# One-pass spreads, another order after the last projection, and a VectorE transpose in the inversion: a hybrid encoder block on one core

## The chip, the core and the metric

The kernel runs on one NeuronCore of a Trainium2 chip. The metric is device time in microseconds: the time of one execution on that core, as the median of the runs taken. A profile is one execution more, recorded by the hardware profiler; its trace has a row for each instruction of TensorE (PE, with its weight loads as PEld), VectorE (DVE), ScalarE (ACT) and GpSimd (POOL), and for the transfers that SyncE (SP) issues.

## The reference, cut to what matters

One layer works on 256 tokens of width 1024, all in float32. In short form:

```python
h = rmsnorm(x); p = h @ w_in                    # about 9500 columns, split below
# branch A, gated DeltaNet, 8 heads of 128:
qkv = silu(causal_conv4(p_qkv)); q, k = l2norm(q), l2norm(k)
gc  = cumsum(-exp(A_log) * softplus(a + dt_bias))            # per head, along time
m   = strict(k_beta @ k.T * exp(gc_i - gc_j)); T = inv(I + m)  # unit lower triangular
# branch B, RWKV-7, 16 heads of 64:
p   = p + (shift1(p) - p) * mu                               # r, k, v, xw, xa, xg
decay = exp(-exp(-softplus(-(w0 + tanh(xw) @ w2)) - 0.5))
kk  = l2norm(k * k_k);  o = rwkv7_scan(r, decay, k, v, kk, sigmoid(a0 + xa @ a2))
yB  = (groupnorm(o) * ln_w + ln_b + bonus) * (sigmoid(xg) @ g2)
x   = x + (sigmoid(gA) * (yA @ proj_a) + sigmoid(gB) * (yB @ proj_b)) @ w_out
x   = x + moe(rmsnorm(x))                                    # top 4 of 32 experts
out = rmsnorm(x)
```

Both recurrences are done in blocks of 128 tokens, so both need the inverse of unit triangular 128x128 matrices.

## The kernel before, in words

Work on TensorE runs in one written order, and each engine has its own program; semaphores join them. There is no planner: the order in the code is the order on the engine.

**Projection units.** The columns of `w_in` that feed the mixers come in 28 units of 256 columns (`UNITS`: k, q, v, then rk, r, rv, then gb). A unit is 48 products of 128x256. Each value is split into a rounded high part and the rest (fp32r, which takes one pass through the array), and a unit is high*high, high*low and low*high (L455 to L457). ScalarE makes the high part of the weights (L1037), GpSimd the low part (L1802), three units ahead. Behind each unit stand small jobs in plain fp32, whose products show as two records each: the 16 gate columns behind unit 0 (`gates`, L434), the 256 low-rank columns behind unit 1 (`low_rank`, L440), sums of squares, and from unit 14 on (`HEAD0`) one head of branch A at a time (`head`).

**Heads.** `head(h)` spreads the rows of cumulated decays (`RW`, 8 partitions, 512 columns, one row for each head) over 128 partitions by a product with a selector block of the constants (`spread`, L479), and makes k k^T and k q^T (L481). VectorE then adds and caps (`exponents`, L1391), ScalarE takes the exponential, and VectorE multiplies (`finish`: L1400 from SBUF to SBUF, L1401 from PSUM). PE may start head h when `finish` of head h-2 is done (`head_done`).

**Behind the last unit** PE makes for branch B, in this order: the cumulated decays, 16 products of 128 columns (L548), with 8 products of one column for the decay of the chunk between them (L550); VectorE scales those (`cc`, L1464); then 8 products that spread the inverse norms of kk over the partitions (L557, from `RN`, 16 partitions), which wait for `cc` because the last pair uses its bank; VectorE multiplies them in (`T1`, L1468); then `inverse(0)`.

**Inversion.** `inverse(v)` runs three times (branch A, then both halves of branch B), on 16 matrices in four groups g. It starts with `seed` (L571); at each of five levels PE makes W = M*G (`first_half`, L581), ScalarE copies it (L1175), PE makes G*W (`second_half`, L589), and VectorE writes the new cells by a mask (`copy_predicated`, L1489) and transposes the group (L1491), as both the matrix and its transpose are needed. At the last of them (`LEVELS - 2`, the join of the 32-blocks) PE makes the transpose too, by a second set of products (L592), and one `copy_predicated` takes both (L1487); `diagonal` (L1478) copies the result out. A corner step follows (L599, L606, L1500).

**The second norm.** The group norm of branch B is spread in the same way (L864, from `RV`), and VectorE makes from it the input of `proj_b` (L1624, L1629, L1618), on which the products of `branch` (L845 to L847) wait pair by pair.

**After the mixers** come `w_out`, the router, and 32 experts, whose weights SyncE streams, 12 MB for each expert, into four slots for gate and up and two for down; a slot is loaded again when PE has read it.

## Time and profile before

| | us |
|---|---|
| median of 3 runs (lowest, highest) | 1527.81 (1525.97, 1533.28) |
| the profiled execution | 1527.37 |
| its span, first to last instruction | 1525.6 |
| PE busy in it | 1447.5 |
| DVE, ACT, POOL busy in it | 533.6, 302.6, 174.7 |
| mean granted TensorE clock | 0.986 |

The profiled execution is 1.8 us longer than its span: that is what lies around the instructions. Sums below are made against 1527.37, which is 0.4 us under the median. A busy PE is not a PE at its peak, as the ends of its pipelined products are modelled; the step from the start of one product to the start of the next is the better measure.

### The profile page before, as it was taken

The page shows a single profiled execution, that of the slowest core. Times are in us where ns is not written, and L with a number is a line of the kernel's source. Part 1 is how long each engine was busy: PE and PEld are TensorE (multiplying, and loading weights), DVE is VectorE, ACT ScalarE, POOL GpSimd, SP SyncE. Part 2 cuts the span into 40 slices and gives each one's busy share as a digit, 9 for nine tenths or more (in the row PEclk, how much of TensorE's full clock was granted, in tenths as well). Part 3 has the DMA queues.
Part 4 walks back from the last instruction along what each step waited for, and adds up shares of the span by engine and source line. Part 5 has one row for each costly group of instructions (what it writes and reads, how often), then busy time and mean ns, then how long its engine had stood idle before and what let it go on. Part 6 is the DMA issues. An engine that isn't in the chain of part 4 may idle for free.

```text
span 1525.6 us, 23111 instructions
## 1 busy us (share of the span) xinstructions
PE 1447.5 (95%) x9908; PEld 827.8 (54%) x9908; DVE 533.6 (35%) x947; ACT 302.6 (20%) x482; POOL 174.7 (11%) x46
## 2 busy tenths in 40 slices
PE   9999999999999999999999999999999999999996
PEld 8998889998987873333333333333333333333332
DVE  4785726573713642222312222222212213122222
ACT  6575454341312320000100000010001001000101
POOL 5576530000002600000000000000000000000000
PEclk9999999999999889999999999999999999999999
DMA  8554330211028537999999999999999999999992
GB/s 264 166 164 140 112 111 3 71 43 30 30 76 305 203 128 310 429 427 427 427 430 427 427 426 429 429 427 426 428 429 428 427 427 429 429 427 426 429 428 117
DMA packets 78029, 461.83 MB, mean 303 GB/s; under 512 B 5425, under 2 KB 47921, under 8 KB 53266
## 3 DMA queue, kind: packets, MB, share of 16 engines
q1 hardware_dynamic: 77970, 460.95, 74.2%
q8 instruction: 49, 0.80, 0.2%
q14 instruction: 10, 0.08, 0.0%
HBM read 459.88 MB, written 1.05 MB: 302 GB/s over the span
## 4 chain that ended last, share of the span: by engine, by line
PE 50%; DMA 43%; DVE 5%; issue 1%; ACT 1%; POOL 0%; POOLq 0%; SPq 0%; DVEq 0%
DMA scr<-in_w_gate_up 42%; PE ps L950 12%; PE ps L641 5%; PE ps L455 4%; PE ps L456 3%; PE ps L457 3%; PE ps L980 3%; PE ps L581 2%; PE ps L589 2%; PE ps L957 1%; DVE scr L1570 1%; PE ps L481 1%; PE ps L479 1%; PE ps L925 1%; PE ps L571 0%
## 5 line engine op out<-in xcount | busy, mean ns | idle before, releaser
L950 PE MATMUL ps<-ring,arena 128*64 128x512 f32 x1536 | 344.1, 595 | 10.4 <-DMA ring<-in_w_gate_up 10.3
L950 PEld LDWEIGHTS ps<-ring,arena 128*64 128x64 f32 x1536 | 106.7, 137 | 231.1 <-issue 195.2
L980 PE MATMUL ps<-scr,arena 128*64 128x512 f32 x1024 | 226.8, 595 | 0.0
L1316 ACT ACTIVATE arena<-arena 128x512 f32<-128x512 f32 x32 | 20.2, 630 | 869.9 <-DVE arena L1750 869.9
L1750 DVE TENSOR_SCALAR arena<-ps 128x512 f32<-128x512 f32 x32 | 22.1, 692 | 442.5 <-PE ps L957 442.5
L980 PEld LDWEIGHTS ps<-scr,arena 128*64 128x64 f32 x1024 | 70.7, 137 | 152.2 <-issue 127.9
L950 PE MATMUL ps<-scr,arena 128*64 128x512 f32 x512 | 116.6, 597 | 31.4 <-DMA scr<-in_w_gate_up 31.4
L455 PE MATMUL ps<-scr_r 128*128 128x256 f32 x448 | 131.1, 293 | 1.9 <-DVE scr_r L1355 1.9
L1802 POOL TENSOR_TENSOR ring_r<-ring,scr_r 128x2048 fp32r<-128x2048 f32 x26 | 120.1, 4624 | 72.0 <-ACT scr_r L1037 71.9
L456 PE MATMUL ps<-scr_r 128*128 128x256 f32 x448 | 127.8, 285 | 0.0
L457 PE MATMUL ps<-scr_r,ring_r 128*128 128x256 f32 x448 | 127.7, 285 | 0.0
L1763 DVE COPY arena<-ps 64x512 f32<-64x512 f32 x64 | 44.1, 689 | 230.7 <-PE ps L980 230.3
L950 PEld LDWEIGHTS ps<-scr,arena 128*64 128x64 f32 x512 | 34.6, 136 | 112.2 <-issue 58.5
L455 PEld LDWEIGHTS ps<-scr_r 128*128 128x128 f32 x448 | 87.0, 194 | 5.5 <-issue 3.3
L456 PEld LDWEIGHTS ps<-scr_r 128*128 128x128 f32 x448 | 87.1, 194 | 0.4 <-issue 0.2
L457 PEld LDWEIGHTS ps<-scr_r,ring_r 128*128 128x128 f32 x448 | 87.0, 194 | 0.0
L641 PE MATMUL ps<-arena,ring 128*128 128x256 f32 x384 | 85.9, 380 | 0.0
L933 PEld LDWEIGHTS ps<-arena 128*128 128x128 f32 x544 | 63.3, 191 | 27.1 <-issue 26.2
L641 PEld LDWEIGHTS ps<-arena,ring 128*128 128x128 f32 x384 | 71.9, 190 | 10.3 <-issue 1.1
L925 PE MATMUL ps<-arena 128*128 128x512 f32 x136 | 69.2, 594 | 1.5 <-DVE arena L1763 1.5
L933 PE MATMUL ps<-arena 128*128 128x128 f32 x544 | 69.7, 281 | 0.1
L957 PE MATMUL ps<-arena,cst 1*64 1x512 f32 x256 | 61.8, 600 | 0.0
(364 smaller groups left out, 1668.0 us busy)
## 6 DMA issues: line engine op xcount, KB each, us to landing
ring<-in_w_gate_up SPq DMA_DIRECT2D x96, 2048.0 KB, 24.1
scr<-in_w_down SPq DMA_DIRECT2D x64, 2048.0 KB, 20.9
scr<-in_w_gate_up SPq DMA_DIRECT2D x32, 2048.0 KB, 25.9
ring<-in_w_in SPq DMA_DIRECT2D x37, 1024.0 KB, 5.2
ring<-in_proj_a SPq DMA_DIRECT2D x4, 1024.0 KB, 5.1
ring<-in_proj_b SPq DMA_DIRECT2D x2, 2048.0 KB, 8.0
ring<-in_w_out SPq DMA_DIRECT2D x2, 2048.0 KB, 11.6
cst<-in_consts SPq DMA_DIRECT2D x1, 1168.0 KB, 12.7
```

The costliest lines, as they stand in the source:

```text
L455: mm(out, wh, hTh[:, k, :], start=k == 0, stop=False)
L456: mm(out, wh, hTl[:, k, :], start=False, stop=False)
L457: ins = mm(out, wl, hTh[:, k, :], start=False, stop=k == KT - 1)
L581: ins = mm(cell(r, g, 0, q), M0[r, 4 * g + q, r], G[r, g, 0, q, :], start=True, stop=True)
L641: ins = mm(ps[:, bank, T * (n // 2):T * (n // 2 + 1)], uw[f % 2][:, k, P * (n // 2):P * (n // 2 + 1)], src[:, k, :], start=k == 0, stop=k ...
L925: ins = mm(ps[:, bank, :], PgT[:, par_, c, :], ysb[:, par_, 512 * n:512 * (n + 1)], start=False, stop=last, skip_group_check=True)
L933: ins = mm(ps[:, 7, P * k:P * (k + 1)], H2[:, c, P * kk:P * (kk + 1)], Psel[:, c, :], start=c == 0, stop=c == NT - 1)
L950: ins = mm(ps[s, 4 + n % 2, :], xgT[:, par_, k, 64 * q:64 * q + 64], gu_slot(k // 2)[:, 2048 * (k % 2) + 512 * n:2048 * (k % 2) + 512 * (n ...
L957: ins = mm(ps[s, 4 + n % 2, :], cst[0:1, K_ONE:K_ONE + 64], brow[n // 2][:, 512 * (n % 2):512 * (n % 2 + 1)], start=False, stop=True, skip ...
L980: ins = mm(ps[64 * n:64 * n + 64, 6, :], actT[:, j, 64 * h:64 * h + 64], dn_slot(h)[:, j, 512 * n:512 * (n + 1)], start=h == 0 and j == 0, ...
L1763: ins = V.tensor_copy(ysb[64 * q:64 * q + 64, par_, 512 * n:512 * (n + 1)], ps[64 * n:64 * n + 64, 6, :])
L1802: Q.tensor_tensor(uw_r[n % 4], uw[n % 4], high[n % 3].bitcast(F32), ALU.subtract).then_inc(S("low_ready"), 1)
```

## The change

Four edits stand in the diff.

1. *Spreads.* The selector blocks and the rows that they spread become fp32r. The rows are split into a high part at one set of partitions and the rest 32 partitions further on, the selector stands at both, and one product adds the two (40 partitions for the heads, 48 for the norms). GpSimd rounds the selector in place behind unit 9; VectorE clears the row tiles and makes the low rows; for `RN` and `RV` it also makes the high rows behind the reciprocal.
2. *Order behind the last unit.* Norm spreads first, pair by pair as the banks of the last units come free; then the decays; then the 8 one-column products, together, behind VectorE's reading of the norms; then the seeds, of which only the last group waits for `cc`.
3. *Low-rank.* The low-rank product moves from behind unit 1 to behind the gates.
4. *Join.* PE makes no transpose at the last join. VectorE copies the 32x32 cells from PSUM and transposes them from PSUM, two copies and two transposes for each group.

```diff
@@ -77,9 +77,10 @@
     c[:, K_CAP:K_CAP + 2 * P] = np.where(np.concatenate([strict, incl], 1) > 0, 60.0, FAR)
     c[:, K_INCC:K_INCC + P] = incl - incl[:, 63:64]
     for h in range(HEADS):
-        c[h, K_SEL + h * P:K_SEL + (h + 1) * P] = 1
-        for w in range(2):
-            c[64 + 2 * h + w, K_SEL + h * P + 64 * w:K_SEL + h * P + 64 * w + 64] = 1
+        for low in (0, 32):
+            c[low + h, K_SEL + h * P:K_SEL + (h + 1) * P] = 1
+            for w in range(2):
+                c[64 + low + 2 * h + w, K_SEL + h * P + 64 * w:K_SEL + h * P + 64 * w + 64] = 1
 
     c[:64, K_DUO + 14] = c[64:, K_DUO + 15] = 1
     j = np.arange(P) % 64
@@ -133,7 +134,7 @@
             return sems[name]
 
 
-        cst = sb("cst", [P, K_N])
+        cst, cst_r = both_types("cst", [P, K_N])
         msk = sb("msk", [P, (LEVELS - 1) * 2 * 64], U8)
         par = sb("par", [P, 2 * P])
         omm = sb("omm", [P, 26])
@@ -141,7 +142,7 @@
         small = sb("small", [P, 256])
 
         lora = sb("lora", [P, 2, T])
-        x = sb("x", [P, NT, D])
+        x, x_r = both_types("x", [P, NT, D])
 
         ring, ring_r = both_types("ring", [P, 6 * 2048])
         scr, scr_r = both_types("scr", [P, 6 * 2048 + 16])
@@ -167,7 +168,7 @@
 
         def spread(m, duos=False):
 
-            return cst[64:80, K_SEL + P * m:K_SEL + P * (m + 1)] if duos else cst[0:8, K_SEL + P * m:K_SEL + P * (m + 1)]
+            return cst_r[64:112, K_SEL + P * m:K_SEL + P * (m + 1)] if duos else cst_r[0:40, K_SEL + P * m:K_SEL + P * (m + 1)]
 
         def cols8(j, n=T, k=8):
 
@@ -207,16 +208,19 @@
         QD, S1 = R[4][:, 0:1024], R[4][:, 1024:2048]
         EG = [R[4][:, 1024 + P * n:1024 + P * (n + 1)] for n in range(2)]
         xb = x.rearrange("p c d -> p (c d)")
-        RW = xb[0:8, 0:512]
+        xb_r = x_r.rearrange("p c d -> p (c d)")
+        RW, RW_high, RW_low = xb_r[0:40, 0:512], xb_r[0:8, 0:512], xb_r[32:40, 0:512]
         E = [xb[:, 512 + 512 * n:1024 + 512 * n] for n in range(2)]
         AA = xb
         Z, V = ring[:, 8192:10240], ring[:, 10240:12288].rearrange("p (c d) -> p c d", c=2)
         RV = R[0][64:80, 0:T]
+        RV2, RV_high, RV_low = (arena_r[a:b, T:2 * T] for a, b in ((64, 112), (64, 80), (96, 112)))
         diag = [R[10][:, P * c:P * (c + 1)] for c in range(NT)]
 
         LS = ring[:, 4096:8192]
         lw = LS[0:65, 3072:3072 + T]
         RN = LS[64:80, 3328:3328 + T]
+        RN2, RN_high, RN_low = (ring_r[a:b, 7680:7680 + T] for a, b in ((64, 112), (64, 80), (96, 112)))
 
         WARM = R[8][:, 0:384]
 
@@ -470,7 +474,8 @@
             def head(h):
 
                 if h == 0:
-                    pe.wait_ge(S("rows_copied"), 1)
+                    pe.wait_ge(S("rows_low"), 1)
+                    pe.wait_ge(S("sel_rounded"), 1)
                     pe.wait_ge(S("vT_read"), 4)
                 else:
                     pe.wait_ge(S("ge_ready"), h)
@@ -485,7 +490,6 @@
                 unit(n)
                 if n == 0:
                     gates()
-                if n == 1:
                     low_rank()
                 if 3 <= n < 11:
                     squares(n - 3)
@@ -507,7 +511,7 @@
 
                     pe.wait_ge(S("conv_done"), CONVS)
                     pe.wait_ge(S("gate_step"), 1 + 3)
-                    pe.wait_ge(S("rows_copied"), 1)
+                    pe.wait_ge(S("rows_low"), 1)
                     for w in range(4):
                         for q in range(4):
                             ins = tr(ps[:, w, P * q:P * (q + 1)], W3[4][:, 4 * (w % 2) + q, P * (w // 2):P * (w // 2 + 1)], ident)
@@ -541,22 +545,23 @@
                     for u in range(4):
                         mm(ps[:, u, :], lw[:, P * (u // 2):P * (u // 2 + 1)], LS[0:65, 512 * (u % 2):512 * (u % 2) + 512], start=True, stop=True).then_inc(S("raa_ready"), 1)
 
+            pe.wait_ge(S("norm_inverse"), 1)
+            for m in range(8):
+                if m % 2 == 0:
+                    pe.wait_ge(S("gb_read"), m // 2 + 1)
+                ins = mm(ps[:, 4 + m // 2, T * (m % 2):T * (m % 2 + 1)], spread(m, True), RN2, start=True, stop=True)
+                if m % 2:
+                    ins.then_inc(S("norm_spread"), 1)
             pe.wait_ge(S("raa_read"), 4 + 4)
-            pe.wait_ge(S("gb_read"), 1)
             for m in range(8):
                 for c in range(NT):
-                    mm(ps[:, m // 2, P * (2 * (m % 2) + c):P * (2 * (m % 2) + c + 1)], SG[:, c, P * m:P * (m + 1)], inclc, start=True, stop=True)
-                    if c:
-                        ins = mm(ps[:, 4, 504 + m:505 + m], SG[:, c, P * m:P * (m + 1)], cst[:, K_INC + 63:K_INC + 64], start=True, stop=True)
+                    ins = mm(ps[:, m // 2, P * (2 * (m % 2) + c):P * (2 * (m % 2) + c + 1)], SG[:, c, P * m:P * (m + 1)], inclc, start=True, stop=True)
                 if m % 2:
                     ins.then_inc(S("rg_ready"), 1)
-            pe.wait_ge(S("norm_inverse"), 1)
-            pe.wait_ge(S("gb_read"), 4)
-            pe.wait_ge(S("rcc_ready"), 1)
+            pe.wait_ge(S("norm_used"), 4)
             for m in range(8):
-                ins = mm(ps[:, (5, 6, 7, 4)[m // 2], T * (m % 2):T * (m % 2 + 1)], spread(m, True), RN, start=True, stop=True)
-                if m % 2:
-                    ins.then_inc(S("norm_spread"), 1)
+                ins = mm(ps[:, 7, 504 + m:505 + m], SG[:, 1, P * m:P * (m + 1)], cst[:, K_INC + 63:K_INC + 64], start=True, stop=True)
+            ins.then_inc(S("cc_ready"), 1)
 
             def inverse(v):
 
@@ -587,9 +592,6 @@
                     for q in range(4):
                         for r in (lo, hi):
                             ins = mm(cell(r, 4 + g, 0, q), G[r, g, 1, q, :], WS[r, g, q, :], start=True, stop=True)
-                        if l == LEVELS - 2:
-                            for r in (lo, hi):
-                                ins = mm(cell(r, 4 + g, 1, q), WS[r, g, q, :], G[r, g, 1, q, :], start=True, stop=True)
                     ins.then_inc(S("t_ready"), 1)
 
                 def corner_first(g):
@@ -607,8 +609,8 @@
                     ins.then_inc(S("t_ready"), 1)
 
                 for g in range(4):
-                    if v == 0:
-                        pe.wait_ge(S("norm_used"), (4, 1, 2, 3)[g])
+                    if v == 0 and g == 3:
+                        pe.wait_ge(S("rcc_ready"), 1)
                     elif v == 1:
                         pe.wait_ge(S("rm_read"), (4, 8, 16, 16)[g])
                     seed(g)
@@ -861,7 +863,7 @@
                 piece(11, n, 0)
             pe.wait_ge(S("norm_inverse"), 3)
             for m in range(8):
-                ins = mm(ps[:, 4 + m // 2, T * (m % 2):T * (m % 2 + 1)], spread(m, True), RV, start=True, stop=True)
+                ins = mm(ps[:, 4 + m // 2, T * (m % 2):T * (m % 2 + 1)], spread(m, True), RV2, start=True, stop=True)
                 if m % 2:
                     ins.then_inc(S("norm_spread"), 1)
 
@@ -1160,7 +1162,8 @@
                     af(tb[:, 3, :, :], t3, ACT.Exp).then_inc(S("gate_row"), 1)
                 if n == 11:
                     act.wait_ge(S("rows_ready"), 1)
-                    af(RW, ps[0:8, 1, :], ACT.Copy).then_inc(S("rows_copied"), 1)
+                    act.wait_ge(S("rows_zeroed"), 1)
+                    af(RW_high, ps[0:8, 1, :], ACT.Copy).then_inc(S("rows_copied"), 1)
             def identities(v):
 
                 act.wait_ge(*[(S("u_ready"), 28), (S("got_ready"), 2), (S("rot_ready"), 1)][v])
@@ -1456,18 +1459,27 @@
                     dve.wait_ge(S("sq_summed"), 8)
                     dve.wait_ge(S("gate_step"), 1 + 2)
                     V.tensor_scalar(qs, ps[:, 3, 48:64], EPS * P, EPS * P * EPS, ALU.mult, ALU.add).then_inc(S("gate_step"), 1)
+                if n == 12:
+                    dve.wait_ge(S("rows_copied"), 1)
+                    V.tensor_tensor(RW_low, ps[0:8, 1, :], RW_high.bitcast(F32), ALU.subtract).then_inc(S("rows_low"), 1)
+                    dve.wait_ge(S("lora_ready"), 2)
+                    V.memset(RN2.bitcast(F32), 0.0)
+                if n == 9:
+                    V.memset(RW.bitcast(F32), 0.0).then_inc(S("rows_zeroed"), 1)
                 if n == 22:
                     dve.wait_ge(S("norm_roots"), 1)
-                    V.reciprocal(RN, RN).then_inc(S("norm_inverse"), 1)
-
-            dve.wait_ge(S("rg_ready"), 4)
-            V.tensor_scalar(cc, ps[:, 4, 504:512], DECAY, None, ALU.mult).then_inc(S("rcc_ready"), 1)
+                    then(V.reciprocal(RN, RN))
+                    then(V.tensor_copy(RN_high, RN))
+                    V.tensor_tensor(RN_low, RN, RN_high.bitcast(F32), ALU.subtract).then_inc(S("norm_inverse"), 1)
+
             for q in range(4):
                 dve.wait_ge(S("norm_spread"), q + 1)
                 for m in (2 * q, 2 * q + 1):
                     ins = V.scalar_tensor_tensor(out=T1[:, T * m:T * (m + 1)], in0=R[9][:, T * m:T * (m + 1)], scalar=par[:, P_KK + m:P_KK + m + 1],
-                                                 in1=ps[:, (5, 6, 7, 4)[q], T * (m % 2):T * (m % 2 + 1)], op0=ALU.mult, op1=ALU.mult)
+                                                 in1=ps[:, 4 + q, T * (m % 2):T * (m % 2 + 1)], op0=ALU.mult, op1=ALU.mult)
                 ins.then_inc(S("norm_used"), 1)
+            dve.wait_ge(S("cc_ready"), 1)
+            V.tensor_scalar(cc, ps[:, 7, 504:512], DECAY, None, ALU.mult).then_inc(S("rcc_ready"), 1)
 
             def inverse(v):
                 four = lambda r, b, w: ps[r, b, T * w:T * (w + 1)].rearrange("p (u t) -> p u t", u=4)
@@ -1484,7 +1496,11 @@
                             dve.wait_ge(S("ti_ready"), 4 * v + g + 1)
                         dve.wait_ge(S("t_ready"), 28 * v + 4 * l + g + 1)
                         if l == LEVELS - 2:
-                            V.copy_predicated(G[:, g, :, :, :], keep, ps[:, 4 + g, :].rearrange("p (w u t) -> p w u t", w=2, u=4)).then_inc(S("t_done"), 1)
+                            for r in (32, 96):
+                                join = ps[r:r + 32, 4 + g, 0:T].rearrange("p (u t) -> p u t", u=4)[:, :, 0:32]
+                                V.tensor_copy(G[r:r + 32, g, 0, :, 0:32], join)
+                                ins = V.transpose(G[r - 32:r, g, 1, :, 32:64], join)
+                            ins.then_inc(S("t_done"), 1)
                         else:
                             V.copy_predicated(G[:, g, 0, :, :], keep[:, 0], ps[:, 4 + g, 0:T].rearrange("p (u t) -> p u t", u=4)).then_inc(S("t_kept"), 1)
                             dve.wait_ge(S("t_kept"), 20 * v + 4 * l + g + 1)
@@ -1608,8 +1624,12 @@
                 V.tensor_tensor(o, ps[:, 4 + q, :], o, ALU.mult).then_inc(S("gg_read"), 1)
             dve.wait_ge(S("gg_read"), 4)
             gated(1, 0)
+            dve.wait_ge(S("norm_sums"), 1)
+            V.memset(RV2.bitcast(F32), 0.0)
             dve.wait_ge(S("norm_roots"), 3)
-            V.reciprocal(RV, RV).then_inc(S("norm_inverse"), 1)
+            then(V.reciprocal(RV, RV))
+            then(V.tensor_copy(RV_high, RV))
+            V.tensor_tensor(RV_low, RV, RV_high.bitcast(F32), ALU.subtract).then_inc(S("norm_inverse"), 1)
             gated(2, 1)
 
             def branch_low(q):
@@ -1800,13 +1820,17 @@
                 else:
                     pool.wait_ge(S("high_ready"), n + 2)
                     Q.tensor_tensor(uw_r[n % 4], uw[n % 4], high[n % 3].bitcast(F32), ALU.subtract).then_inc(S("low_ready"), 1)
+                if n == 9:
+
+                    pool.wait_ge(S("cst_more"), 16)
+                    Q.tensor_copy(cst_r[:, K_SEL:K_SEL + HEADS * P], C(K_SEL, HEADS * P)).then_inc(S("sel_rounded"), 1)
 
             pool.wait_ge(S("vT_read"), 4)
             pool.wait_ge(S("gate_row"), 1 + 2)
             pool.wait_ge(S("u_ready"), 28)
             by_head = lambda r: r.rearrange("p (h t) -> p h t", h=HEADS)
             Q.tensor_tensor(by_head(X), by_head(R[3][:, 0:1024]), tb[:, 1, 0, :].unsqueeze(2).broadcast_to([P, HEADS, P]), ALU.mult).then_inc(S("gx_ready"), 1)
-            pool.wait_ge(S("rg_ready"), 4)
+            pool.wait_ge(S("cc_ready"), 1)
             Q.memset(TT[:, :, 0:64], 0.0).then_inc(S("tt_zeroed"), 1)
 
             pool.wait_ge(S("tt_zeroed"), 1)
```

## Rows read from the trace of the kernel before

**Rows 1.** Windows by stage: busy us of PE, PEld, DVE, ACT, POOL; clock; DMA share, GB/s.

```profile
540.00:575.00 35.00, 34.16 (x201) 29.31 (x200) 16.31 (x59) 7.77 (x11) 0.00 (x0) 0.88 0.27 106
...
620.00:1525.00 905.00, 842.38 (x3931) 304.50 (x3929) 210.88 (x405) 62.08 (x68) 0.00 (x0) 1.00 0.98 415
```

**Rows 2.** Timeline of PE, two heads: start, us, engine, line, shapes, [idle before].

```profile
131.15 1.12 PE L479 MATMUL ps<-x,cst 8*128 8x512 f32 x2
132.20 1.13 PE L481 MATMUL ps<-arena 128*128 128x256 f32 x4
...
139.49 0.66 PE L479 MATMUL ps<-x,cst 8*128 8x512 f32 x1 [0.42 <-DVE arena L1401]
```

**Rows 3.** Timelines of DVE and POOL in the same stretch.

```profile
133.37 0.88 DVE L1391 SCALAR_TENSOR_TENSOR x<-ps,small,cst 128x256 f32<-128x256 f32 x2 [0.37 <-PE ps L481]
134.16 4.58 DVE L1400 TENSOR_TENSOR arena<-arena 128x128 f32<-128x128 f32 x1
...
133.97 4.62 POOL L1802 TENSOR_TENSOR ring_r<-ring,scr_r 128x2048 fp32r<-128x2048 f32 x1 [3.23 <-ACT scr_r L1037]
```

**Rows 4.** Timeline of PE from the last unit to the inversion.

```profile
228.29 0.28 PE L457 MATMUL ps<-scr_r,ring_r 128*128 128x256 f32 x1
228.41 0.60 PE L548 MATMUL ps<-cst,scr 128*128 128x128 f32 x4
228.86 0.28 PE L550 MATMUL ps<-cst,scr 128*128 128x1 f32 x2
...
234.18 3.98 PE L557 MATMUL ps<-ring,cst 16*128 16x256 f32 x16 [0.35 <-DVE small L1464]
239.22 3.68 PE L571 MATMUL ps<-cst,arena 64*64 64x64 f32 x64 [1.06 <-DVE scr L1468]
242.66 0.63 PE L581 MATMUL ps<-scr,arena 64*64 64x64 f32 x7
```

**Rows 5.** Timelines of ACT and DVE in the same stretch.

```profile
228.61 0.60 ACT L1139 ACTIVATE arena<-ps 128x512 f32<-128x512 f32 x1 [1.22 <-PE ps L457]
...
235.31 2.60 DVE L1468 SCALAR_TENSOR_TENSOR scr<-arena,par,ps 128x256 f32<-128x256 f32 x6 [1.28 <-PE ps L557]
```

**Rows 6.** Window there, columns as in the first group.

```profile
237.40:244.10 6.70, 5.64 (x95) 4.98 (x95) 4.70 (x12) 0.32 (x1) 0.00 (x0) 0.50 0.01 2
```

**Rows 7.** Timeline of PE at the join of the first inversion.

```profile
259.26 0.29 PE L589 MATMUL ps<-arena,scr 64*64 64x64 f32 x4
259.37 0.29 PE L592 MATMUL ps<-scr,arena 64*64 64x64 f32 x4
...
260.19 0.65 PE L581 MATMUL ps<-scr,arena 64*64 64x64 f32 x16
```

**Rows 8.** Timeline of DVE there.

```profile
259.48 0.45 DVE L1491 STREAM_TRANSPOSE scr<-scr 128x256 f32<-128x256 f32 x1
260.41 0.73 DVE L1487 COPY_PREDICATED scr<-msk,ps 128x512 f32<-128x512 uint8 x1 [0.48 <-PE ps L592]
...
264.26 0.73 DVE L1487 COPY_PREDICATED scr<-msk,ps 128x512 f32<-128x512 uint8 x1 [0.17 <-PE ps L592]
264.89 0.48 DVE L1478 COPY scr<-scr 64x256 f32<-64x256 f32 x2
265.29 0.82 DVE L1500 COPY scr<-ps 64x256 f32<-64x256 f32 x2
```

**Rows 9.** Timelines of PE and DVE at the second norm.

```profile
491.04 4.88 PE L864 MATMUL ps<-arena,cst 16*128 16x256 f32 x16
...
498.08 0.58 PE L845 MATMUL ps<-arena_r 128*128 128x256 f32 x1 [0.40 <-DVE arena_r L1618]
...
492.20 0.87 DVE L1624 SCALAR_TENSOR_TENSOR arena<-arena,par,ps 128x256 f32<-128x256 f32 x2 [7.27 <-PE ps L864]
```

**Rows 10.** Window behind the gates, and the low-rank product on PE's timeline.

```profile
22.60:29.00 6.40, 6.40 (x31) 6.40 (x31) 3.82 (x6) 5.11 (x4) 6.40 (x2) 0.50 0.82 290
...
31.91 7.07 PE L440 MATMUL ps<-arena,ring 128*128 128x256 f32 x32
```

## The prediction

> **What bounds the kernel now.** I read the windows by stage first, then the list of waits of PE and its weight loads, then the timelines around each edit. In the expert stage DMA is busy 98% of 905 us, but in the 35 us of routing before it only 27% [rows 1]: the first weights are there, their slots are full, and the stream starts again only when the first expert frees a slot. So the experts are a fixed tail that starts when the mixers and the routing are done, and a microsecond saved on the chain of the mixers is a microsecond of the total. In the mixers PE sets that chain. The list of waits gives PE some 12 us of idle time in the first 575 us, nearly all in waits of 0.3 to 2.6 us; elsewhere its products follow one another. So a product taken away there is worth the step from its start to the next start, unless another engine is the next to be late.
>
> **Spreads of the heads.** A head spread takes 132.20 - 131.15 = 1.05 us now [rows 2]; there are eight. A single-pass product of 256 columns takes 228.41 - 228.29 = 0.12 us [rows 4], so one of 512 takes 0.24. A change between fp32 and fp32r costs something: 0.24 is the lower bound, 0.50 the upper (twice the 0.24, as no row shows such a product between fp32 ones); I take 0.30. That is 8 x 0.75 = 6.0 us (4.4 to 6.5). PE's wait of 0.42 us [rows 2] goes too, if nothing takes its place. What could: VectorE's L1400, 128x128, took 4.58 us because it began at 134.16, 0.19 us behind GpSimd's L1802 at 133.97, and ended 0.15 us behind its end [rows 3]; all eight rows of L1400 have 3.9 to 4.6 us. L1391 before it waits for PE's L481, which will end 0.75 us earlier, but VectorE is busy with the mix of the unit (L1443) until about 132.93, so L1391 can move from 133.37 to 132.93 and L1400 to 133.72, which is 0.25 us ahead of GpSimd. The Trainium skill, in "SBUF — State Buffer" (Who interferes with whom), says that VectorE with two SBUF inputs and a GpSimd instruction that reads SBUF exclude each other for a whole instruction, and that the order of issue decides who waits; the rows agree with it, and by it the stall would vanish. Sum for the heads: 6.0 + 0.4 = 6.4 us. If VectorE still loses, `head_done` comes 8.3 us behind the end of a unit, as now (131.15 to 139.49), against a PE period of 7.85 - 0.75 = 7.1; a wait of 1.2 us then stands once, after which the phase of the engines has shifted, as now, where one wait is followed by none. With the upper bound for the product the heads give 4.4 - 0.8 = 3.6 at the least, and 6.9 at the most.
>
> **What feeds them.** GpSimd's rounding of the selector (1024 columns) is half the columns of L1802, so at most 2.3 us [rows 3]; low parts are made more than 5 us ahead of their use there, which covers it. VectorE's clearing and low rows fall into units 9 and 12, whose products keep PE busy for 5.8 us each. Behind the reciprocals two short instructions and two waits are added, about 1 us, and up to 4.6 more if GpSimd holds them up [rows 3]. `RN` is ready some 30 us before its use; `RV` has some 8 us, which is the cover that could go. I take nothing for all of these, and nothing as the gain; without cover `RV` would cost up to 1 us.
>
> **Order behind the last unit.** From 228.41 to the first product of level 1 at 242.66 PE takes 14.25 us [rows 4]: decays and single columns to 233.8, a wait for `cc`, spreads in 0.25 us per record, a wait of 1.06 us for VectorE, and seeds in 3.44 us. After: three pairs of norm spreads at once, 6 x 0.12, to 229.2; the last waits for ScalarE's last gate, which ends at 229.21 [rows 5], so the pairs end at 229.5. Decays: 228.41 to 233.83 is 5.42, less eight single columns of 0.14 (228.86 to 229.00 [rows 4]), leaves 4.30, to 233.8. VectorE's norms take eight of about 0.43 us ([rows 5], 2.60 for six) from 228.9 to 232.4: hidden under the decays. Single columns, 1.12, to 234.9. Seeds: 16 records take 0.93/2 = 0.47 us at full clock [rows 7], so 1.9 for four groups, to 236.8; `cc` is hidden under the first three. ScalarE's exponentials need the decays only, and begin behind its table load as now. That is 5.9 us. Besides, the granted clock was 0.50 (1.2 GHz) from 237.4 to 244.1 [rows 6], behind the spreads of 16 partitions and through the seeds; the first two groups of level 1 took 1.66 us there against 0.93, another 0.7. Less 0.3 for VectorE's start on level 0, 6.3 us. Bounds: 6.6 if that start costs nothing, and 3.4 if the clock falls for the same 6.7 us somewhere in the inversion, 6.7 x (1 - 0.47/0.83) = 2.9.
>
> **Join, three times.** Each group now costs 1.40 us of PE (259.26 to 260.19 for L589 and L592, and 0.47 for L581); half of the 0.93 goes [rows 7], so PE needs 0.93. VectorE now does one masked copy of 0.73 and a copy out of about 0.2 [rows 8]; after, it does two copies and two transposes of 128 elements. No row has one. L1500 takes 0.40 from start to start for 256 elements, so one costs 0.20 to 0.40. By the slope, 0.73 for 512 and 0.45 for 256 make 0.31 for 128, less the overlap of 0.07 that the pairs of L1478 and L1500 show [rows 8]: I take 0.24. VectorE is then late next: from 259.97 (behind L1491), four joins of 0.96 and three copies out of 0.2 end at 264.5, against 264.99 now. So 0.5 us each, 1.5 in all, not the 1.9 each that PE loses. Bounds: with 0.20, 1.15 x 3 = +3.5; with 0.40, end at 267.0, 3 x -2.0 = -6. The Trainium skill, in "VectorE: DVE Perf Modes" (The TRN2 errata), gives VectorE 120 cycles plus the elements from PSUM, so that many small tiles pay the fixed part each; at its 0.96 GHz that is estimated at 0.26 us for one of these and 0.9 us in place of the 1.5, a sum 0.6 us later. No run here shows such a small one yet.
>
> **Second norm.** The first pair of L864 takes 1.0 us until VectorE starts at 492.20 [rows 9]; two single-pass products take 0.24. After that VectorE sets the pace (PE waits at 498.08 for L1618 [rows 9]), so PE's shorter work is hidden behind it: 0.7 us. The clock is at half there from 493.7 to 503.6 in the windows; depending on when it rises, -0.8 to +2.2.
>
> **Low-rank.** PE does the same products, and the unit-1 chain behind them (ScalarE, GpSimd for unit 4) has more than 5 us of cover before unit 4. The clock is at half from 22.6 to 29.0 [rows 10], behind the gates. Today unit 1 runs in that stretch at 0.21 us instead of 0.12; then low-rank would, whose 0.21 us per record [rows 10] would be 0.42, a little worse: -0.3 us. Bounds -0.5 and, if the clock stays up, +2.8.
>
> **Sum.** 6.4 + 6.3 + 1.5 + 0.7 - 0.3 = 14.6, so 1527.4 - 14.6 = **1512.8 us**. All low bounds together: 3.6 + 3.4 - 6 - 0.8 - 0.5 = -0.3, so 1527.7; all high: 6.9 + 6.6 + 3.5 + 2.2 + 2.8 = 22.0, so 1505.4.
>
> **Rivals.** (a) *The clock falls behind the single columns*, 1.1 us of products of one column just ahead of the inversion: for it, the gates, which are thin products too, are followed by half clock; against it, decays mixed with single columns kept full clock until 237.4. 1512.8 + 2.9 = 1515.7; 0.17. (b) *The join pays.* From 0.27 us per instruction on it gains nothing; at 0.33 it loses 0.9 each: 1512.8 + 1.5 + 2.8 = 1517.1; 0.15. (c) *VectorE loses to GpSimd and the spread costs 0.50*: 3.6 instead of 6.4, 1515.6; 0.10. (d) *The spread is not one pass*, because 40 partitions or the rounding in place bring it back to the old step: 6.4 for the heads, 8 x (0.47 - 0.12) = 2.8 and 0.7 go, 1522.7; against it, units run so all the time; 0.03. (e) *Slower*: the join alone, if each of its instructions costs over 0.55 us. Then 16 x 0.55 + 0.67 = 9.5 us from 259.97 stand against 5.0 now, 4.4 us lost three times, which takes the other 13.1. At 0.60 it is 1530. Against it, 256 elements take 0.45 [rows 8], so this needs a cost per block that no row has; 0.04. (f) *The early clock stays up* with low-rank behind the gates: 1510; 0.05. The forecast has 0.46.
>
> **Range and chances.** The forecast's own range is 1509 to 1516, from the bounds of the spread and the join near the values taken. (a), (b), (c) and (f) lie inside 1506 to 1520, with room for one more stretch at half clock, which moves with the execution; (d), (e) and sums of two rivals lie outside. 0.5% is 7.6 us, about what a measurement of this kernel can tell from no change: under 1520.2 is faster. All but (d), (e) and the far part of (b) are: 0.89; same 0.07; slower 0.04.
>
> **What would show it.** Right: L479 as single records, the next instruction 0.3 us later; L1400 well under 1 us; no wait of PE at L479; L581 first about 8.4 us behind the last L457; at the join four VectorE instructions of about 0.3 us, and PE waiting for them; L845 first 0.7 us earlier against L641. Wrong: L1400 still above 4 us; a granted clock of 0.50 in level 1; the join of a group above 1.4 us; or the expert stage starting earlier but ending no earlier.

## The result, and the profile after

The changed kernel takes 1521.29 us (median of 11 runs, 1517.28 to 1524.92) against 1527.83 (11 runs, 1525.70 to 1533.68): a ratio of 0.9951, 95% interval 0.9935 to 0.9966. It is 6.5 us faster by the medians and 7.5 by the ratio (5.2 to 9.9 by its interval); 14.6 were forecast, and 1521.29 lies above the range of 1506 to 1520. Its profiled execution, 1517.37 us with a span of 1515.6, was one of the quicker ones: its mean granted clock was 0.988, the other ten had 0.983 to 0.988.

First PE from the heads to the inversion (the changed kernel's timeline of PE; columns: start, busy time, line, tile, shape, count, in brackets the wait ahead of it):

```profile
127.39 0.50 PE L484 MATMUL ps<-x_r,cst_r 40*128 40x512 f32 x1
127.82 1.13 PE L486 MATMUL ps<-arena 128*128 128x256 f32 x4
...
134.63 0.50 PE L484 MATMUL ps<-x_r,cst_r 40*128 40x512 f32 x1
...
219.95 1.26 PE L552 MATMUL ps<-ring_r,cst_r 48*128 48x256 f32 x8
...
221.14 3.84 PE L558 MATMUL ps<-cst,scr 128*128 128x128 f32 x32
...
224.81 1.84 PE L563 MATMUL ps<-cst,scr 128*128 128x1 f32 x16
...
226.59 2.08 PE L576 MATMUL ps<-cst,arena 64*64 64x64 f32 x64
...
228.50 0.63 PE L586 MATMUL ps<-scr,arena 64*64 64x64 f32 x16
```

A head's spread is one record, 0.43 us from its start to the next, where [rows 2] had 1.05, and PE waits in none of the heads. From the end of the last unit to level 1 it is 8.55 us (219.95 to 228.50), where [rows 4] had 14.25. VectorE and GpSimd beside the second head (the same timeline, of those two engines):

```profile
129.94 0.28 DVE L1403 TENSOR_TENSOR arena<-arena 128x128 f32<-128x128 f32 x1
...
130.22 4.62 POOL L1822 TENSOR_TENSOR ring_r<-ring,scr_r 128x2048 fp32r<-128x2048 f32 x1 [2.62 <-ACT scr_r L1039]
```

The 128x128 product that took 4.58 us in [rows 3] takes 0.28 to 0.29 in all eight heads: it begins some 0.28 us ahead of GpSimd's instruction and is over as that one begins. Up to here all goes nearly as forecast. Then the last join of the first inversion (VectorE's timeline, one group and what follows; then PE's in the same stretch):

```profile
246.63 0.28 DVE L1501 COPY scr<-ps 32x128 f32<-32x128 f32 x1
246.93 0.31 DVE L1502 STREAM_TRANSPOSE scr<-ps 32x128 f32<-32x128 f32 x1
247.25 0.30 DVE L1501 COPY scr<-ps 32x128 f32<-32x128 f32 x1
247.56 0.32 DVE L1502 STREAM_TRANSPOSE scr<-ps 32x128 f32<-32x128 f32 x1
247.91 0.29 DVE L1490 COPY scr<-scr 64x256 f32<-64x256 f32 x1
248.21 0.28 DVE L1501 COPY scr<-ps 32x128 f32<-32x128 f32 x1
```
```profile
249.51 0.50 PE L601 MATMUL ps<-scr,arena 64*64 64x64 f32 x5 [0.61 <-DVE scr L1502]
...
251.09 0.50 PE L601 MATMUL ps<-scr,arena 64*64 64x64 f32 x5 [0.62 <-DVE scr L1502]
...
253.41 3.61 PE L652 MATMUL ps<-scr 128*128 128x128 f32 x16 [0.51 <-DVE scr L1516]
```

VectorE needs 0.32 us for each of the four, from start to start, and 0.30 for the diagonal (the 64x256 copy): 248.21 - 246.63 = 1.58 us per group. Before, a group took 1.40 on PE ([rows 7], [rows 8]). PE therefore waits twice in each inversion, and right behind it the 16 products of L652 take 3.46 us (253.41 to 256.87): 0.216 each, twice the 0.118 of full clock. The windows show what that is (the changed kernel; columns: stretch, its length, busy time and count of PE, PEld, DVE, ACT and POOL, granted clock, DMA share, GB/s):

```profile
22.00:29.00 7.00, 7.00 (x38) 6.30 (x38) 3.96 (x7) 5.11 (x4) 7.00 (x2) 1.00 0.86 308
228.00:246.00 18.00, 17.93 (x616) 17.80 (x612) 17.18 (x42) 7.43 (x23) 0.00 (x0) 1.00 0.02 5
253.40:256.80 3.40, 3.38 (x16) 3.39 (x17) 2.29 (x1) 0.00 (x0) 0.00 (x0) 0.51 0.00 0
334.00:342.00 8.00, 7.31 (x49) 7.04 (x47) 5.38 (x14) 1.28 (x3) 0.00 (x0) 0.58 0.00 0
410.00:421.00 11.00, 10.31 (x47) 9.27 (x45) 2.48 (x5) 1.27 (x3) 0.00 (x0) 0.53 0.01 2
```

The half clock (1.2 GHz) that stood at the start of the inversion in [rows 6] is gone from there, and it now stands behind each of the three inversions. In the changed kernel's list of waits of PE from 225 to 620 us (line that waited, engine and line waited for, sum, times, longest), the join is the second largest; only the wait behind the second norm is larger:

```profile
PE ps L847 <- DVE arena_r L1638: 4.0, 3, 3.2
PE ps L601 <- DVE scr L1502: 3.7, 6, 0.6
PE ps L881 <- POOL ring_r L1848: 2.6, 1, 2.6
```

Where the 10.0 us of the two profiled executions came from, by starts of PE's rows: up to the first head 3.15 us; the heads and the units between 5.3; the order behind the last unit 5.7; the three inversions -1.3, and the stretches behind them -1.6, -1.3 and -4.1; the second norm 0.6; from `branch` to the first expert 3.5. The first of these is luck of that execution: its first 40 us ran at full clock throughout ([rows 10] had 0.50 in part of it), which none of the other profiled executions of this study does. The last can't be put down to an edit either: from `branch` to the experts the profiled executions take some 76 us or some 80, and kernels with the same code there fall into both groups (76.1 in low_rank_back, 79.8 in undo_join). So the median, 6.5 us faster, tells more than the 10.0.

### The profile page after: what moved, and what is told of

Same layout as the page of the kernel before. It is cut to its first block, busy times and chain, and to the rows that moved or that the text cites. A ratio compares the mean times of both kernels' runs of the same rounds, so it can differ in the third digit from the quotient of the medians.

```text
span 1515.6 us, 22723 instructions
## 1 busy us (share of the span) xinstructions
PE 1433.0 (95%) x9692; PEld 817.4 (54%) x9692; DVE 514.3 (34%) x991; ACT 302.0 (20%) x482; POOL 176.2 (12%) x47
## 3 DMA queue, kind: packets, MB, share of 16 engines
HBM read 459.88 MB, written 1.05 MB: 304 GB/s over the span
## 4 chain that ended last, share of the span: by engine, by line
PE 45%; DMA 43%; DVE 9%; issue 1%; ACT 1%; POOL 0%; POOLq 0%; SPq 0%; DVEq 0%
DMA scr<-in_w_gate_up 43%; PE ps L952 12%; PE ps L643 6%; PE ps L459 4%; PE ps L460 4%; PE ps L461 4%; PE ps L982 3%; DVE scr L1505 2%; DVE scr L1507 2%; PE ps L959 1%; DVE scr L1586 1%; PE ps L486 1%; PE ps L927 1%; DVE scr L1502 1%; DVE arena L1776 0%
## 6 DMA issues: line engine op xcount, KB each, us to landing
cst<-in_consts SPq DMA_DIRECT2D x1, 1168.0 KB, 13.1
```

## The experiments

Two theories stood at the start. A: the new join is bound by VectorE, and the waits that it gives PE are followed by half clock behind each inversion. B: the join costs nothing worth naming, and half clock comes and goes with the execution. Ratios are to the kernel before, run on the same chip; they are taken over the runs and not from the two medians. The kernel before ran at 1526.14 to 1529.47 on the chips used, so a difference of 3 us between the medians of two rows that come from different chips says little; the ratios are the safer comparison.

| kernel | median us | ratio | 95% interval |
|---|---|---|---|
| changed kernel | 1521.29 | 0.9951 | 0.9935 to 0.9966 |
| undo_join | 1514.63 | 0.9921 | 0.9899 to 0.9943 |
| unread_products | 1520.64 | 0.9958 | 0.9940 to 0.9977 |
| lean_join | 1512.09 | 0.9902 | 0.9878 to 0.9926 |
| low_rank_back | 1522.36 | 0.9973 | 0.9959 to 0.9986 |
| join_alone | 1534.88 | 1.0043 | 1.0024 to 1.0061 |
| idle_filled | 1516.19 | 0.9915 | 0.9886 to 0.9943 |
| spreads_alone | 1518.45 | 0.9946 | 0.9926 to 0.9966 |
| order_alone | 1524.36 | 0.9990 | 0.9973 to 1.0007 |
| low_rank_alone | 1528.97 | 1.0003 | 0.9991 to 1.0015 |
| lean_filled | 1509.95 | 0.9868 | 0.9850 to 0.9887 |
| waits_filled | 1509.24 | 0.9864 | 0.9847 to 0.9882 |
| waits_sized | 1506.87 | 0.9860 | 0.9833 to 0.9887 |

What the joins and the clock behind them cost is read best from three stretches of PE's rows: from the first product of level 1 of an inversion to the seeds of the next one, and from the third's level 1 to the spreads of the second norm (us, each a difference of two starts):

| kernel | first | second | third | sum |
|---|---|---|---|---|
| before | 79.02 | 72.10 | 93.44 | 244.56 |
| join_alone | 80.70 | 73.83 | 98.32 | 252.85 |
| changed kernel | 80.57 | 73.82 | 98.43 | 252.82 |
| undo_join | 78.56 | 72.07 | 93.43 | 244.06 |
| unread_products | 81.07 | 73.10 | 94.46 | 248.63 |
| idle_filled | 79.02 | 70.88 | 93.89 | 243.79 |
| lean_join | 77.20 | 70.71 | 95.38 | 243.29 |
| lean_filled | 77.27 | 69.13 | 92.14 | 238.54 |

**The old join put back (undo_join).**

```diff
             ins = mm(cell(r, 4 + g, 0, q), G[r, g, 1, q, :], WS[r, g, q, :], start=True, stop=True)
+        if l == LEVELS - 2:
+            for r in (lo, hi):
+                ins = mm(cell(r, 4 + g, 1, q), WS[r, g, q, :], G[r, g, 1, q, :], start=True, stop=True)
...
-        for r in (32, 96):
-            join = ps[r:r + 32, 4 + g, 0:T].rearrange("p (u t) -> p u t", u=4)[:, :, 0:32]
-            V.tensor_copy(G[r:r + 32, g, 0, :, 0:32], join)
-            ins = V.transpose(G[r - 32:r, g, 1, :, 32:64], join)
-        ins.then_inc(S("t_done"), 1)
+        V.copy_predicated(G[:, g, :, :, :], keep, ps[:, 4 + g, :].rearrange("p (w u t) -> p w u t", w=2, u=4)).then_inc(S("t_done"), 1)
```

> The changed kernel with the old join put back: PE makes the transposed products again, VectorE does one masked copy of 512 elements per group. Theory A (the new join is bound by VectorE, four instructions of 0.31 us and a diagonal of 0.28 per group, and the waits of PE that it makes are followed by half clock behind each inversion): the inversions lose their 0 to 0.9 us, the granted clock stays at 1.00 behind them, and the time falls by about 5 us from 1521.3 to 1516 (1514 to 1518); PE's waits of 0.6 us for L1502 are gone. Theory B (the join costs nothing worth naming; half clock comes and goes with the execution): 1520 to 1522.

1514.63 us. The three stretches take 244.06 us in place of 252.82, 8.8 less. The row behind the first inversion and its windows (the kernel with the old join; stretches behind the three inversions):

```profile
255.05 2.05 PE L655 MATMUL ps<-scr 128*128 128x128 f32 x16 [0.51 <-DVE scr L1515]
```
```profile
255.00:263.00 8.00, 7.95 (x56) 7.54 (x57) 5.71 (x3) 1.02 (x1) 0.00 (x0) 1.00 0.00 0
335.50:343.50 8.00, 8.00 (x58) 7.83 (x58) 5.65 (x11) 1.19 (x2) 0.00 (x0) 0.79 0.00 0
409.50:420.50 11.00, 11.00 (x71) 10.22 (x72) 1.23 (x1) 1.20 (x2) 0.00 (x0) 1.00 0.01 1
```

Theory A holds, and B falls. The wait of 0.51 us for the last copy stands in both kernels, so it isn't that one; the clock behind the second inversion falls here too, by less, as it does in the kernel before. What is left of the change, 12.9 us by the medians and 12.1 by the ratio, is close to what was forecast for it without the join (13.1).

**The new join alone (join_alone)**: the kernel before with the two hunks of the join.

> The kernel before with the new join alone. Theory A (the join costs 0.44 us per inversion in VectorE's pace, and the half clock that follows its waits up to 1.6, 1.3 and 4 us behind the three inversions): 1527.5 + 1.3 + 5 = 1534 (1530 to 1536). Rival (the join costs only together with the other edits, whose shorter mixers bring it to another place): 1527 to 1529.

1534.88 us, ratio 1.0043: the join alone makes the kernel slower, by 3.7 to 9.3 us. Its stretches are longer by 8.3, as in the changed kernel, and the half clock stands at the same three places (windows of that kernel behind its inversions):

```profile
268.30:271.70 3.40, 3.36 (x18) 3.36 (x19) 2.29 (x1) 0.00 (x0) 0.00 (x0) 0.57 0.02 5
350.80:357.00 6.20, 6.19 (x31) 6.19 (x32) 3.89 (x9) 0.60 (x1) 0.00 (x0) 0.54 0.00 0
426.80:437.00 10.20, 10.20 (x42) 9.34 (x42) 1.23 (x1) 0.60 (x1) 0.00 (x0) 0.60 0.00 0
```

That half clock only comes and goes with the execution does not fit either: low_rank_back (below), which has the new join too, takes 252.92 us for the three stretches, as the other two do, while the five profiled executions with the old join (before, undo_join, and the three kernels below with one other part alone) take 242.4 to 246.2.

**PE's idle time filled (idle_filled).** This parts the two costs of the join: VectorE's pace is left as it is, and PE gets something to do.

```diff
+                def idle(g):
+                    for q in range(4):
+                        for r in (lo, hi):
+                            mm(cell(r, g, 1, q), M0[r, 4 * g + q, r], cst[r, K_NID2:K_NID2 + 64], start=True, stop=True)
...
                 for g in range(4):
+                    if g > 1:
+                        idle(g - 2)
                     corner_first(g)
...
+                idle(2)
                 corner_second(3)
+                idle(3)
```

> The changed kernel with 32 more products of 64x64 per inversion, read by nobody, issued where PE waits in the join and the corners: eight each ahead of the third and fourth corner, ahead of the last corner product and behind it, 0.47 us a time. They read constants and the matrix, so VectorE's pace is not touched. Theory A (PE's idle time is what half clock follows): the inversions stay at 24.9 us, the granted clock stays at 1.00 behind them, 1521.3 - 5 = 1516. Rival (idle time isn't what it follows): half clock as in the changed kernel, 1521 to 1522.

1516.19 us, with products that compute nothing. The join's rows are unchanged on VectorE, and the granted clock stays up (windows of that kernel behind its inversions):

```profile
255.60:263.60 8.00, 7.98 (x56) 7.57 (x57) 5.71 (x3) 1.03 (x1) 0.00 (x0) 1.00 0.01 2
336.50:344.50 8.00, 7.97 (x90) 7.50 (x91) 6.03 (x13) 1.20 (x2) 0.00 (x0) 1.00 0.00 0
409.30:420.30 11.00, 10.97 (x70) 10.21 (x71) 1.22 (x1) 1.20 (x2) 0.00 (x0) 1.00 0.01 1
```

So the cost of the join is two costs. VectorE's pace is 0.46 us for each inversion (against undo_join in the first and third stretch, 79.02 to 78.56 and 93.89 to 93.43; in the second, where undo_join has half clock, against order_alone, 70.88 to 70.42), 1.4 in all; half clock behind PE's idle time is the rest: 252.82 - 243.79 = 9.0 us in the profiled executions, some 5 by the medians and by the ratios (0.9951 to 0.9915, whose intervals just overlap).

**The transposed products put back, read by nobody (unread_products)**: the first part of undo_join's diff without the second.

> The changed kernel with PE's transposed products put back but read by nobody: VectorE still makes the join. VectorE's pace of 1.55 us per group stays and PE fills 0.47 us of each wait. Theory A in its part on the clock (PE's idle time in the join is what half clock follows): granted clock 1.00 behind the inversions, 1517 to 1518.5. Rival (the clock has another cause, and only the pace of VectorE costs): no faster than the changed kernel, 1521 to 1522, half clock behind the inversions as before.

1520.64 us, no faster than the changed kernel, and yet the clock was better in the profiled execution: the third stretch was free of half clock, the first two were not, and the three are 4.2 us shorter, which the medians don't show. The fillers did away with one of the two waits in each inversion; the other is still there (that kernel's list of waits of PE):

```profile
PE ps L604 <- DVE scr L1505: 1.9, 3, 0.6
```

The expectation also missed a cost. The products stand ahead of the signal to VectorE, which now sets the pace, so each inversion is 0.6 us longer (third stretch, 94.46 against 93.89, both at full clock). Where the filler stands matters: behind the signal, as in idle_filled, the second inversion takes 24.90 us, against 24.87 in the changed kernel, and ahead of it 0.6 more.

**A shorter join (lean_join).**

```diff
-        for r in (32, 96):
-            join = ps[r:r + 32, 4 + g, 0:T].rearrange("p (u t) -> p u t", u=4)[:, :, 0:32]
-            V.tensor_copy(G[r:r + 32, g, 0, :, 0:32], join)
-            ins = V.transpose(G[r - 32:r, g, 1, :, 32:64], join)
-        ins.then_inc(S("t_done"), 1)
+        join = [ps[r:r + 32, 4 + g, 0:T].rearrange("p (u t) -> p u t", u=4)[:, :, 0:32] for r in (32, 96)]
+        V.tensor_copy(G[32:64, g, 0, :, 0:32], join[0])
+        V.transpose(G[0:32, g, 1, :, 32:64], join[0])
+        V.transpose(G[64:96, g, 1, :, 32:64], join[1]).then_inc(S("t_done"), 1)
...
-            if g:
-                diagonal(g - 1)
-    diagonal(3)
+    for g in range(4):
+        diagonal(g)
```

> The changed kernel with a shorter join on VectorE: the copy of partitions 96 to 127 is left out, since nothing reads that part, and the four diagonals come behind the four joins. Three instructions of 0.315 us are 0.95 us per group, against 0.93 us of PE's own work. If VectorE's pace is the cost: an inversion is shorter by 4 x (1.55 - 0.95) = 2.4 us, three by 7, so 1514; if the waits also pull the clock down, up to 4 more, 1510 to 1514. If the join isn't what costs: 1520 to 1522.

1512.09 us. A group takes 249.80 - 248.83 = 0.97 us (that kernel's timeline of VectorE):

```profile
248.83 0.28 DVE L1500 COPY scr<-ps 32x128 f32<-32x128 f32 x1
249.13 0.31 DVE L1501 STREAM_TRANSPOSE scr<-ps 32x128 f32<-32x128 f32 x1
249.45 0.32 DVE L1502 STREAM_TRANSPOSE scr<-ps 32x128 f32<-32x128 f32 x1
249.80 0.28 DVE L1500 COPY scr<-ps 32x128 f32<-32x128 f32 x1
```

PE no longer waits for VectorE inside the join, and an inversion is 1.36 us shorter than with the old one (78.56 - 77.20). By its rows the edit of the change does pay at three instructions and nothing between the groups; against undo_join the ratios, 0.9902 and 0.9921, are too near to tell. PE still stands idle in the corners, and half clock took 3.3 us of the third stretch (95.38 against 93.43 less 1.36).

**Both (lean_filled)**: lean_join with the fillers of idle_filled.

> The shorter join (copy of partitions 96 to 127 left out, diagonals behind the joins) with the 32 unread products per inversion where PE waits in the join and corners. The shorter join's profiled execution lost 1.7 us to half clock behind the second inversion and 3.4 behind the third. Theory A (idle time of PE is what half clock follows): these go, 1512.1 - 2 to 4 = 1509 (1507.5 to 1511). Rival (the products delay the corners by as much as the clock gives): 1512 to 1513.

1509.95 us, ratio 0.9868, faster than either kernel. All three stretches are at full clock, 14.3 us shorter than in the changed kernel.

**Fillers at two later waits (waits_filled, waits_sized)**: lean_filled, and products of 128x128 (`ident` by `ones`, unread) ahead of the waits of `branch` and of the second half of the last projections. waits_sized has (12, 1, 1, 0) and 10 * n in the two places.

```diff
+            def busy(n):
+                for _ in range(n):
+                    mm(ps[:, 3, 0:P], ident, ones, start=True, stop=True)
...
                         if u == 4 and f == 0 and k % 2 == 0:
+                            busy((22, 3, 3, 0)[k // 2])
                             pe.wait_ge(S("input_low"), 4 + k // 2 + 1)
...
             for n in range(2):
+                busy(20 * n)
                 pe.wait_ge(S("low_ready"), 26 + 10 + 2 * n)
```

> The same, and unread products also where PE waits for VectorE behind the second norm (22, 3 and 3 of 128x128, 3.3 us) and for GpSimd ahead of the second half of the branch projections (20, 2.4 us). In the shorter join's trace the clock is at half for 6 us behind the first and for 3 us behind the second. Theory A: there PE is paced by VectorE for the first 4 us, so half of the rest comes back, 1.5, and 1.5 behind GpSimd's wait: 3 us under lean_filled, 1506 (1504.5 to 1508). Rival (the clock falls there for another reason): same as lean_filled.

1509.24 us: no gain that can be told from lean_filled, with a mean granted clock of 0.994 in place of 0.991. The fillers were too many: `branch` began 6.07 us behind the start of the spreads, 4.38 in lean_filled. A product in float32 makes two records here, so 22 of them lasted from 474.34 to 479.27, 4.9 us (that kernel's timeline of PE):

```profile
474.34 5.18 PE L850 MATMUL ps<-cst 128*128 128x128 f32 x44
479.27 0.36 PE L863 MATMUL ps<-arena_r 128*128 128x256 f32 x1
```

> waits_filled with fewer of the unread 128x128 products: 12, 1 and 1 behind the second norm and 10 ahead of the second half of the branch projections. In waits_filled's trace one such product takes 0.235 us, twice what was reckoned, so 22 took 4.9 us against a wait of 3.2 and 20 took 4.4 against 2.5. If that is why waits_filled gained nothing: 1.7 us less behind the norm and some of the 1.9 ahead of the second half, 1509.2 - 2 = 1507 (1505.5 to 1508.5), granted clock still 1.00 there. Rival (VectorE and GpSimd set the pace of these stretches whatever PE's clock): 1509 to 1510 again.

1506.87 us, ratio 0.9860. The median is where it was expected; the ratio, beside a kernel before that ran at 1526.14 on that chip, can't be told from waits_filled and lean_filled. Whether the two later fillers gain anything stays open.

**The other parts, one at a time.** low_rank_back is the changed kernel with `low_rank()` behind unit 1 again; low_rank_alone, spreads_alone and order_alone are the kernel before with the hunks of that part alone.

> The changed kernel with the low-rank product moved back behind unit 1. Theory (the early clock stays up because the low-rank product follows the thin gate products): half clock from about 22 to 29 us again, +2.8 us, so 1524. Rival (the early clock comes and goes with the execution, or low-rank has no part in it): 1521, within 1 us of the changed kernel.

> The kernel before with the low-rank product behind the gates alone. Theory (the early half clock comes in most executions whichever of the two follows the gates, and the changed kernel's profiled execution without it was a lucky one): within 1.5 us of the kernel before, 1527, half clock between about 22 and 30 us. Rival (low-rank behind the gates keeps the clock up): 1524.5, granted clock 1.00 in the first 40 us.

1522.36 and 1528.97 us: alone, the low-rank product gains nothing that can be measured (1.0003). In low_rank_back the ratio is 0.0022 above that of the changed kernel, with intervals that overlap, and the medians are 1.1 us apart; whether it gains about 1 us there stays open. The half clock in the early mixers comes either way (low_rank_alone):

```profile
22.00:29.00 7.00, 7.00 (x33) 6.05 (x33) 4.29 (x7) 5.64 (x6) 7.00 (x2) 0.76 0.86 308
```

> The kernel before with the single-pass spreads of heads and norms alone; order, join and low-rank product as before. From the changed kernel's trace: eight heads at 0.43 instead of 1.05 us and the wait gone, 5.4; first norm's records at 0.15 instead of 0.25, 0.8; second norm 0.6. Sum 6.8, so 1520.7 (1519 to 1522). Rival (what feeds them costs elsewhere): 1523 or more.

> The kernel before with the order norms, decays, single columns, seeds alone, its spreads still 0.25 us a record. The changed kernel took 8.55 us from the last unit to level 1, against 14.25; 0.8 of that is the spread, so 4.9: 1522.6 (1521.5 to 1524). Rival (the single columns ahead of the seeds are followed by half clock, which takes 2.9 back): 1525.5.

1518.45 us for the spreads: 8.7 us under the kernel before, 5.2 to 11.3 by the interval, which holds the 6.8 expected. That is as much as the whole change gained (0.9946 beside 0.9951). The order alone missed its expectation: a ratio of 0.9990, not the 4.9 us. The rival's time fits that ratio, but not its reason. In its trace the step from the last unit to level 1 is 12.64 us: the two-pass spreads still take 3.64, VectorE's norms are hidden, but half clock comes behind these spreads as in [rows 6] and now lies on the decays, while single columns and seeds run at 1.00 (windows of order_alone: spreads and first decays; the other decays; single columns, seeds):

```profile
229.70:233.00 3.30, 3.30 (x18) 2.63 (x18) 3.06 (x8) 3.14 (x5) 1.22 (x1) 1.00 0.00 0
233.00:237.00 4.00, 4.00 (x24) 4.00 (x23) 0.40 (x2) 2.17 (x4) 0.00 (x0) 0.57 0.00 0
237.00:242.00 5.00, 5.00 (x104) 4.90 (x103) 1.77 (x6) 2.47 (x7) 0.95 (x1) 1.00 0.02 3
```

In spreads_alone the same step takes 13.1 us: its spreads are short, but PE then waits longer for VectorE, and the clock falls in that wait (waits of PE there):

```profile
PE ps L576 <- DVE scr L1483: 2.7, 1, 2.7
```

Alone the order saves 1.6 us there and the spreads 1.2, together 5.7. Short spreads and something else to do behind them need each other.

## Why the prediction was wrong, point by point

**What bounds the kernel**: right. The experts follow the mixers, and what a stretch of PE loses or gains ahead of them reaches the end.

**Spreads of the heads**: forecast 6.4 us, measured 5.3. The mechanism was right in each part: one record, no wait, and VectorE's product ahead of GpSimd by 0.28 us (0.25 forecast) and 0.28 us long. The rule of the Trainium skill in "SBUF — State Buffer" (Who interferes with whom), that the order of issue decides which of the two waits, agrees with that row as far as it goes: begun first, and over as GpSimd's instruction begins, it isn't held up. The product's size was off: 0.43 us, taken at 0.30 between bounds of 0.24 and 0.50.

**What feeds them** cost nothing that shows, as was forecast.

**Order behind the last unit**: forecast 6.3 us, measured 6.2. Level 1 began 8.55 us behind the last product of the units, 5.7 us sooner; 8.4 was forecast. The other 0.5 is half clock gone from level 1 (first stretch, 79.02 before and 78.56 in undo_join), which the new join hides in the changed kernel. The clock stayed at 1.00 from 228 to 246 us, so rival (a), half clock behind the single columns, did not come. That most of the gain needs the short spreads was not said: the sum added the terms as if each stood alone.

**Join**: this is the step that failed, twice over. Its first fault is a size. The prediction took 0.24 us for an instruction of 32x128, a slope of 0.31 less an overlap of 0.07; the trace has 0.32 from start to start. The slope was right and the overlap did not come: each of the four begins when the one ahead of it is over (246.63 + 0.28, then 246.93). The diagonal costs 0.30 and not 0.2. So a group takes 1.58 us and the join loses 0.46 us per inversion, 1.4 in all, where 1.5 was to be won. "No row has one" was true of the shape, but two rows of the trace before stand on either side of it (last columns: sum of busy us, mean ns, idle us before):

```profile
L1450 DVE COPY small<-ps 128x16 f32<-128x16 f32 x1 | 0.2, 161 | 0.0
L1744 DVE COPY arena<-ps 128x256 f32<-128x256 f32 x16 | 6.8, 425 | 42.0 <-PE ps L944 42.0
```

By a straight line between 16 and 256 columns, a copy of 128 from PSUM is estimated at 0.28 us, which by the prediction's own words gains nothing. Rival (b) had nearly the measured price (0.33) and sign, at a loss of 0.9 each; that the loss is half of this is in part a miscount, as two diagonals and not three stand ahead of the last join. The Trainium skill, in "VectorE: DVE Perf Modes" (The TRN2 errata), was drawn on for an estimate of 0.26 us; the measurement, 0.32, lies above that too and decides.

The second fault is larger. The prediction said that PE would wait for VectorE at the join, and priced the wait by its length. It did not ask what the clock does behind such waits, though it asked just that of the gates, the spreads and the single columns. Six waits of 0.6 us came, 3.7 us in all, and half clock behind each inversion: filled with idle products, the changed kernel is some 5 us faster by the medians, and the three stretches are 9.0 us shorter in the profiled executions. The Trainium skill, in "TensorE: Matmul & The Clock Gate" (A second HAM failure mode: psum-queue depth-cycling), tells of a kernel in which short idle moments of PE between groups of products were enough for the clock to swing; idle_filled agrees, with a granted clock of 0.51 to 0.58 in the windows behind the inversions without the fillers and 1.00 with them. So in place of +1.5 us the join stood at -6.7 (1514.63 to 1521.29) or -7.7 (join_alone) by the medians, -4.6 or -6.6 by the ratios. That is 8 to 9 us, or 6 to 8, beside a miss of 8.1 by the medians and 7.1 by the ratio: the join explains all or nearly all of it, and what the other terms missed is within the noise.

**Second norm**: 0.63 us measured (`branch` began 4.39 us behind the start of the spreads; before, 5.02 behind the 491.04 of [rows 9]), 0.7 forecast; VectorE paces it, and PE's first wait there lasts 3.2 us.

**Low-rank**: -0.3 forecast, nothing measurable found alone. Rival (f) came true in one execution by luck: the changed kernel's profiled run had the early clock, and the other kernels' had not.

**Range**: it allowed "one more stretch at half clock" beyond the rivals. The join brought three.

## What to carry to other kernels

A wait that is put on TensorE costs its length and then what the clock does behind it, and the second can be several times the first (here 1.4 us and some 5): read the granted clock in the stretch behind the wait, not only in it. Before work is handed to another engine in small pieces, take the price of one piece from a smaller and a larger instruction of that engine with the same source, take off no overlap that the trace doesn't show for such a pair, count the neighbours that share the engine, and compare the sum with the pace of the work that waits for it. Where a wait can't be avoided, products that nobody reads, put behind the signal to the other engine and no longer than the wait, can hold the clock: they did in the inversions, at next to no cost, and at the two later waits no gain could be told.

## What the runs showed of the hardware

- On VectorE a copy or a transpose of 32x128 from PSUM took 0.28 to 0.32 us and the next began 0.30 to 0.35 us after its start: between copies from PSUM of 128x16 (0.16) and 128x256 (0.43), and no shorter than a copy of 64x256 from SBUF to SBUF (0.27 to 0.29).
- Waits of PE of 0.6 us, two in each join, and the idle corners behind them were followed by a granted clock of 0.51 to 0.60 for 3.4 to some 10 us, behind all three inversions in the changed kernel and in join_alone; with one of the two waits left (unread_products) behind two of them; with products in their place (idle_filled) it stayed at 1.00. The corners' idle time alone was followed by half clock at times (undo_join 0.79, once) and at times not.
- Behind the last unit, spreads in two records each over 16 partitions were followed by half clock in both places where they were put ([rows 6] and order_alone, 0.57). In one record each over 48 partitions, with the decays and eight products of one column behind them, they were not (changed kernel, 1.00 from 228 to 246 us); with a wait of 2.7 us behind them (spreads_alone) they were.
- A 40-partition product of 512 columns in one record took 0.43 us between a unit and a head, where one of 256 columns takes 0.12 in a unit and 0.15 among the norm's spreads.
